# The memory's four key blocks in one run, self attention's small matmuls behind and inside the value blocks

### Which function is being tuned?

```python
a = p[:, :, 0] - lam * p[:, :, 1]                    # self attention, 4 heads
o_att = einsum("bhqk,bkhd->bqhd", a, v)
o_att = rms_norm(o_att, diff_subln) * (1 - lam_init)
...
u = causal_depthwise_conv(u, cc_dw) + cc_dw_b
o_cc = silu(layer_norm(u, cc_ln_g, cc_ln_b))
o_sc = gb * causal_depthwise_conv(gc * hs, sc_dw)
x = x + concatenate([o_att, o_cc, o_sc]) @ w_out
...
kv = rms_norm(mem, mem_norm) @ xa_wkv                # keys: blocks 0-3, values: blocks 4-7
```

### What does the change do?

TensorE multiplies the four key blocks one behind the other. The first group's transposes follow them; its value products and the second group's transposes stand between blocks 4 and 5. The second group's value products and the third group's transposes are put inside block 6, ahead of the variance product that was there already, and the third group's value products stay ahead of block 7. ScalarE and VectorE take their operations in an order that goes with it. No operation is added or dropped, but for one drain ahead of ScalarE's copy of the second tile.

```diff
@@ -941,37 +941,38 @@
                 k_hi(0)
                 split(l, "kv", 3)
                 k_hi(1)
+                split(l, "kv", 4)
+                k_hi(2)
+                split(l, "kv", 5)
+                k_hi(3)
                 aT_copy(0)
                 exp(1)
-                split(l, "kv", 4)
-                k_hi(2)
+                split(l, "kv", 6)
+                act.wait_ge(conv_dve.sem, conv_dve.at(l, "acc"))
+                A(a_hi[:, A_ATT, :], halves_sum[:, 0, :], ACT.Copy).then_inc(conv_act.sem, conv_act.one("acchi"))
+                exp(2)
+                aT_copy(1)
                 o_copy(0)
                 act.drain()
                 for h in range(HEADS):
                     last = A(on_sb[:, 0, h, :], o_sb[:, h, :], ACT.Square, accum_out=sso[:, 0, h:h + 1])
                 last.then_inc(att_act.sem, att_act.one("sso0"))
-                split(l, "kv", 5)
-                k_hi(3)
-                aT_copy(1)
-                exp(2)
-                act.wait_ge(conv_dve.sem, conv_dve.at(l, "acc"))
-                A(a_hi[:, A_ATT, :], halves_sum[:, 0, :], ACT.Copy).then_inc(conv_act.sem, conv_act.one("acchi"))
-                split(l, "kv", 6)
+                act.wait_ge(conv_dve.sem, conv_dve.at(l, "sq"))
+                A(a_hi[:, A_ATT + 2, :], halves_sum[:, 1, :], ACT.Copy).then_inc(conv_act.sem, conv_act.one("sqhi"))
+                split(l, "kv", 7)
+                aT_copy(2)
+                act.wait_ge(conv_dve.sem, conv_dve.at(l, "sc"))
+                A(a_hi[:, A_SC:A_SC + 2, :], accs[:, :, :], ACT.Copy).then_inc(conv_act.sem, conv_act.one("schi"))
+                v_hi(2)
                 act.wait_ge(att_pool.sem, att_pool.at(l, "ro0"))
                 for h in range(HEADS):
                     last = A(on_sb[:, 0, h, :], o_sb[:, h, :], ACT.Copy, scale=ro[:, 0, h:h + 1])
                 last.then_inc(att_act.sem, att_act.one("on0"))
-                split(l, "kv", 7)
-                act.wait_ge(conv_dve.sem, conv_dve.at(l, "sc"))
-                A(a_hi[:, A_SC:A_SC + 2, :], accs[:, :, :], ACT.Copy).then_inc(conv_act.sem, conv_act.one("schi"))
-                act.wait_ge(conv_dve.sem, conv_dve.at(l, "sq"))
-                A(a_hi[:, A_ATT + 2, :], halves_sum[:, 1, :], ACT.Copy).then_inc(conv_act.sem, conv_act.one("sqhi"))
-                v_hi(2)
-                aT_copy(2)
                 split(l, "out", 0)
                 act.wait_ge(conv_pe.sem, conv_pe.at(l, "var"))
                 A(std[:, :], VAR[:, 0:T], ACT.Sqrt, bias=eps[:, 0:1]).then_inc(conv_act.sem, conv_act.one("std"))
                 split(l, "out", 1)
+                act.drain()
                 o_copy(1)
                 act.wait_ge(conv_dve.sem, conv_dve.at(l, "norm"))
                 for c in range(2):
@@ -1465,26 +1466,26 @@
                                        ).then_inc(att_dve.sem, att_dve.one("lam"))
                 taps(range(22, 24))
                 combine(0)
+                split(l, "kv", 2)
                 kx_lo_part(0)
-                split(l, "kv", 2)
+                scores(2)
                 split(l, "kv", 3)
                 kx_lo_part(1)
-                scores(2)
-                combine(1)
+                taps(range(24, 26))
                 split(l, "kv", 4)
                 kx_lo_part(2)
-                taps(range(24, 26))
+                taps(range(26, 29))
                 split(l, "kv", 5)
-                taps(range(26, 31))
+                combine(1)
+                taps(range(29, 31))
                 V.tensor_tensor(acc[:, :, :], acc[:, :, :], acc2[:, :, :], ALU.add)
                 dve.drain()
                 V.tensor_tensor(halves_sum[:, 0, :], acc[:, 0, :], acc[:, 1, :], ALU.add
                                 ).then_inc(conv_dve.sem, conv_dve.one("acc"))
-                combine(2)
+                kx_lo_part(3)
                 dve.wait_ge(conv_act.sem, conv_act.at(l, "acchi"))
                 V.tensor_tensor(a_lo[:, A_ATT, :], halves_sum[:, 0, :], a_hi[:, A_ATT, :].bitcast(F32),
                                 ALU.subtract).then_inc(conv_dve.sem, conv_dve.one("acclo"))
-                kx_lo_part(3)
                 split(l, "kv", 6)
                 dve.wait_ge(conv_pe.sem, conv_pe.at(l, "mean"))
                 for c in range(2):
@@ -1494,12 +1495,13 @@
                 dve.drain()
                 V.tensor_tensor(halves_sum[:, 1, :], sq[:, 0, :], sq[:, 1, :], ALU.add
                                 ).then_inc(conv_dve.sem, conv_dve.one("sq"))
+                combine(2)
+                dve.wait_ge(conv_act.sem, conv_act.at(l, "sqhi"))
+                V.tensor_tensor(a_lo[:, A_ATT + 2, :], halves_sum[:, 1, :], a_hi[:, A_ATT + 2, :].bitcast(F32),
+                                ALU.subtract).then_inc(conv_dve.sem, conv_dve.one("sqlo"))
                 dve.wait_ge(conv_act.sem, conv_act.at(l, "schi"))
                 V.tensor_tensor(a_lo[:, A_SC:A_SC + 2, :], accs[:, :, :], a_hi[:, A_SC:A_SC + 2, :].bitcast(F32),
                                 ALU.subtract).then_inc(conv_dve.sem, conv_dve.one("sclo"))
-                dve.wait_ge(conv_act.sem, conv_act.at(l, "sqhi"))
-                V.tensor_tensor(a_lo[:, A_ATT + 2, :], halves_sum[:, 1, :], a_hi[:, A_ATT + 2, :].bitcast(F32),
-                                ALU.subtract).then_inc(conv_dve.sem, conv_dve.one("sqlo"))
                 split(l, "kv", 7)
                 vx_lo_part(2)
                 split(l, "out", 0)
@@ -2153,7 +2155,8 @@
                     M(bank[:, 0:T], mean_r[:, :], a_lo[:, k, :], start=False, stop=True
                       ).then_inc(conv_pe.sem, conv_pe.one(event))
 
-                BETWEEN = {5: lambda: moment("mean", A_ATT, MEAN), 6: lambda: moment("var", A_ATT + 2, VAR)}
+                BETWEEN = {5: lambda: moment("mean", A_ATT, MEAN),
+                           6: lambda: (pv(1), aT(2), moment("var", A_ATT + 2, VAR))}
 
                 def kv(i):
 
@@ -2182,15 +2185,13 @@
 
                 kv(0)
                 kv(1)
+                kv(2)
+                kv(3)
                 aT(0)
-                kv(2)
+                kv(4)
                 pv(0)
-                kv(3)
                 aT(1)
-                kv(4)
-                pv(1)
                 kv(5)
-                aT(2)
                 kv(6)
                 pv(2)
                 kv(7)
```

More of the change, by code:

```diff
@@ L375, in hymba_kernel @@
         conv_pe = signals("conv_pe", ["tokens", "mean", "var"])
-        conv_act = signals("conv_act", ["rsq", "sig", "sc0", "acchi", "schi", "sqhi", "std", "cchi"])
-        conv_dve = signals("conv_dve", ["gate", "u", "gb", "s", "sc", "acc", "acclo", "sq", "sclo", "sqlo", "norm", "cclo"])
+        conv_act = signals("conv_act", ["rsq", "sig", "sc0", "acchi", "sqhi", "schi", "std", "cchi"])
+        conv_dve = signals("conv_dve", ["gate", "u", "gb", "s", "sc", "acc", "acclo", "sq", "sqlo", "sclo", "norm", "cclo"])
         att_pe = signals("att_pe", "S0 S1 S2 aT0 pv0 aT1 pv1 aT2 pv2 oT0 oT1".split())
-        att_act = signals("att_act", ("q0 q1 k0 tokens k1 dist v elam exp0 kv0 kv1 aT0 exp1 kv2 o0 sso0 kv3 aT1 exp2 on0 kv4 aT2 o1 kv5 "
+        att_act = signals("att_act", ("q0 q1 k0 tokens k1 dist v elam exp0 kv0 kv1 kv2 kv3 aT0 exp1 exp2 aT1 o0 sso0 aT2 kv4 on0 o1 kv5 "
                                       "oT0 oT1").split())
-        att_dve = signals("att_dve", ("lam2 qlo0 qlo1 k0 k1 klo0 klo1 max0 max1 lam a0 kvlo0 kvlo1 max2 a1 kvlo2 a2 kvlo3 kvlo4 "
+        att_dve = signals("att_dve", ("lam2 qlo0 qlo1 k0 k1 klo0 klo1 max0 max1 lam a0 kvlo0 max2 kvlo1 kvlo2 a1 kvlo3 a2 kvlo4 "
                                       "sso1 kvlo5 on1 oT0 oT1").split())
```

### Where does the old version spend its time?

How to read it: one execution, slowest core, us unless ns; L and a number is a source line. 1 busy time by engine, 2 the same in 40 slices (tenths; PEclk the granted TensorE clock), 3 DMA queues, 4 the chain that set the end, 5 groups by cost and what they waited for, 6 DMA issues and landing times.

```text
span 1121.9 us, 20774 instructions
## 1 busy us (share of the span) xinstructions
PE 1112.1 (99%) x8828; PEld 1070.6 (95%) x8828; DVE 830.4 (74%) x1162; ACT 628.3 (56%) x871; POOL 18.0 (2%) x42
## 2 busy tenths in 40 slices
PE   9999999999999999999999999999999999999998
PEld 8999999999899999999999999999999999888886
DVE  7766667999978785655686675589998868866764
ACT  6554555556765654444574554474767756644454
POOL 1000000010000000000000000000100000000000
PEclk9999999999999999999999999999999999999999
DMA  7965654555454376555547655546546444666561
GB/s 269 325 213 188 220 170 175 188 188 185 156 173 164 113 235 223 174 198 193 202 158 247 221 179 194 192 151 208 169 155 221 155 146 150 195 198 209 185 195 52
DMA packets 69932, 211.25 MB, mean 188 GB/s; under 512 B 5072, under 2 KB 28240, under 8 KB 65232
## 3 DMA queue, kind: packets, MB, share of 16 engines
q1 hardware_dynamic: 68864, 209.19, 55.0%
q10 hardware_dynamic: 976, 0.73, 0.2%
HBM read 208.85 MB, written 1.05 MB: 187 GB/s over the span
## 4 chain that ended last, share of the span: by engine, by line
PE 93%; DVE 4%; ACT 1%; DVEq 1%; issue 0%; DMA 0%; ACTq 0%
PE G L1885 10%; PE G L1887 10%; PE G L1886 10%; PE G L1911 8%; PE D L1724 8%; PE D L1716 8%; PE D L1717 8%; PE G L1919 4%; DVE w_lo L1096 2%; PE D L1763 2%; PE D L1761 2%; PE D L1762 2%; PE D L1827 2%; PE D L1829 2%; PE D L1828 2%; PE G L1693 1%
## 5 line engine op out<-in xcount | busy, mean ns | idle before, releaser
L1096 DVE TENSOR_TENSOR w_lo<-w_raw,w_hi 128x2048 fp32r<-128x2048 f32 (+3 forms) x260 | 452.4, 1746 | 106.7 <-ACT w_hi L673 105.6
L673 ACT ACTIVATE w_hi<-w_raw 128x2048 fp32r<-128x2048 f32 (+3 forms) x260 | 383.3, 1481 | 163.6 <-PE G L1887 112.2
L1885 PE MATMUL G<-a,w_hi 128*128 128x256 f32 x990 | 273.7, 276 | 0.3 <-DVE w_lo L1096 0.3
L1887 PE MATMUL G<-a,w_lo 128*128 128x256 f32 x990 | 273.3, 276 | 0.0
L1886 PE MATMUL G<-a,w_hi 128*128 128x256 f32 x990 | 273.3, 276 | 0.0
L1885 PEld LDWEIGHTS G<-a,w_hi 128*128 128x128 f32 x990 | 185.8, 188 | 0.8 <-DVE w_lo L1096 0.5
L1886 PEld LDWEIGHTS G<-a,w_hi 128*128 128x128 f32 x990 | 185.8, 188 | 0.0
L1887 PEld LDWEIGHTS G<-a,w_lo 128*128 128x128 f32 x990 | 185.8, 188 | 0.0
L1717 PE MATMUL D<-hT_lo,w_hi 128*128 128x256 f32 x528 | 145.7, 276 | 0.0
L1716 PE MATMUL D<-hT_hi,w_hi 128*128 128x256 f32 x528 | 145.7, 276 | 0.0
L1724 PE MATMUL D<-hT_hi,w_lo 128*128 128x256 f32 x528 | 145.7, 276 | 0.0
(11 more groups left out here) (309 smaller groups left out, 2085.5 us busy)
## 6 DMA issues: line engine op xcount, KB each, us to landing
w_raw<-w_dram SPq DMA_DIRECT2D x116, 1024.0 KB, 5.0
w_raw<-w_dram SPq DMA_DIRECT2D x151, 512.0 KB, 5.2
m_raw<-memT_dram SPq DMA_DIRECT2D x2, 1024.0 KB, 8.6
w_raw<-w_dram SPq DMA_DIRECT2D x6, 256.0 KB, 5.7
w_raw<-w_dram SPq DMA_DIRECT2D x8, 128.0 KB, 4.4
vx<-mem_dram SPq DMA_DIRECT2D x1, 1024.0 KB, 11.2
out_dram<-vx SPq DMA_DIRECT2D x3, 256.0 KB, 2.2
m_raw<-x_dram SPq DMA_DIRECT2D x2, 256.0 KB, 4.6
```

The source lines that it names most:

```text
L673: A(w_hi[:, part_hi(i)], w_raw[:, part(i)], ACT.Copy).then_inc(s_hi, 1)
L1096: V.tensor_tensor(w_lo[:, part_lo(i)], w_raw[:, part(i)], w_hi[:, part_hi(i)].bitcast(F32), ALU.subtract).then_inc(s_lo, 1)
L1885: M(out, whi[:, w], a_hi[:, k, :], start=(k, u) == (0, 0), stop=False, skip_group_check=True)
L1887: last = M(out, wlo[:, w], a_hi[:, k, :], start=False, stop=k == KD - 1, skip_group_check=True)
```

### What were the times without the change?

| what | value |
|---|---|
| median of 3 runs | 1123.31 us (1123.18 to 1124.47) |
| the profiled execution | 1123.65 us, span 1121.9 us |
| TensorE matmul busy | 1112.1 us (99%) |
| VectorE busy | 830.4 us (74%) |
| ScalarE busy | 628.3 us (56%) |
| chain that ended last | TensorE 93%, VectorE 4%, ScalarE 1% |

### What did the forecast say?

The prediction took TensorE to bound the kernel, busy for 1112.1 of 1121.9 us. From 1123.3 us it subtracted 0.35 saved and added 2.4 of waits and 0.6 of later results: 1126.0 us, between 1123.2 and 1127.8.

### What happened to the run time?

About level: a run takes 0.29% more time than it did.

The changed kernel takes 1126.88 us (median of 8 runs, 1126.45 to 1130.15) against 1123.87 us of the kernel before in the same runs: a ratio of 1.0029, 95% interval 1.0020 to 1.0038. It is slower by 3.0 us. The profiled execution took 1126.65 us.

The account below looks back on a forecast made before the run.

Parts of the forecast that it names:

- TensorE bounds the kernel, so only its own saving and new waits count: Whole kernel: TensorE busy 1112.1 of 1121.9 us, hardly waiting where the change acts; time moves only by its saving and new waits.
- Two runs of small matmuls fewer save about 0.35 us in all, at 0.09 per run: TensorE, two layers: first step behind such a run takes 0.20 us, not 0.11; two runs fewer per layer save about 0.35.
- ScalarE's chain behind the transposes takes 10.2 us, TensorE reaches the product that needs it in 9.0, so it waits 1.2 us per layer: Third group's transposes to first output product: ScalarE needs 10.2 us, TensorE 9.0; wait about 1.2 us per layer, 2.4 summed.
- The last value block's low half and the second tile's transposed outputs come later, a few tenths per layer, 0.6 us in all: Last value block and second tile: both results come later, an estimated few tenths per layer, 0.6 us in the sum.
- The sum: Whole kernel: 1123.3 us before, minus 0.35 saved, plus 2.4 and 0.6 for waits and late results, gives 1126.0 us.
- It could end level if the wait shrank: ScalarE closes up or TensorE's path is longer; wait shrinks to some tenths, 1123.4 us; chance 0.40 for within 0.2%.

### Why was the prediction right, and which terms were off?

The main cause: the change puts the third group's transposes into value block 6 and leaves two ScalarE operations, the short convolution's high half and the first tile's scaling, behind the copy of their result. The second tile's copy, which the first output product needs, then ends at 300.51 us of the span, and TensorE stands. With only these two operations moved ahead of that copy, into 2.26 us in which ScalarE had idled, and TensorE's order as changed, the kernel took 1124.49 us in one set of runs and 1123.73 us in another, against 1126.88 us as changed and 1123.7 to 1123.9 before. With ScalarE's tail order alone in the kernel before it took 1123.80 us. Against the kernel before in the same runs that is 0.7 and 0.0 us in place of 3.0, so 2.3 to 3.0 of the 3.0 us lie in this chain, and it needs the late transposes to cost anything.

- *TensorE bounds the kernel, so only its own saving and new waits count.* Right. Its busy time is 1112.1 us before and 1112.7 after; three new waits per layer carry the loss.
- *Two runs of small matmuls fewer save about 0.35 us in all, at 0.09 per run.* The side was right, the size too small, and the reason does not hold. From the first key block to the third group's value products the first layer takes 41.95 us in place of 42.37 and the second 41.93 in place of 42.20, so 0.69 us in two. But value products with transposes right behind them take 0.89 us from start to start, where they took 0.81 with a block behind them (279.12 to 280.01 in the changed kernel, 294.26 to 295.07 before). So each of the two runs that were joined gives back 0.08 of its 0.09 us. Most of the gain is that TensorE steps faster through the blocks: in the first layer's third and fourth key blocks it does 38 matmuls in 4 us against 36, at the same granted clock of 1.00. Summed over the timelines of these stretches, an estimate, the steps inside the blocks account for about 0.35 us in the first layer and 0.2 in the second. All six traces with the new order of TensorE show the shorter stretch and both with the old order the longer, so it comes with the order; why was not tried.
- *ScalarE's chain behind the transposes takes 10.2 us, TensorE reaches the product that needs it in 9.0, so it waits 1.2 us per layer.* Right in mechanism, the wait somewhat too short. The chain took 10.06 us, from 290.45 to 300.51, and TensorE needs 8.96 where nothing waits; it took 10.44, from 290.18 to 300.62, so 1.48 us more. The difference to 1.2 is mostly that the chain begins 0.27 us behind the variance product, where the forecast let both begin at once. Of the 1.48 us TensorE spent 0.50 ahead of block 7 and 0.97 ahead of the first output product, and 0.07 more in the step behind: 3.1 us in two layers, where 2.4 was forecast.
- *The last value block's low half and the second tile's transposed outputs come later, a few tenths per layer, 0.6 us in all.* The forecast had no row for this, and the term was undersized. The wait for the low half adds nothing of its own: with the convolution's half alone ahead it was gone, and TensorE reached the first output product only 0.53 us sooner, about what the chain had become shorter (0.52). Only where the chain no longer waits does it count: with the scaling alone ahead the wait for the low half stayed and cost 0.50 us from start to start. The transposed outputs cost 0.53 and 0.52 us in the two layers, 1.05 in all, for an idle time of 0.26 each.
- *The sum.* Forecast -0.35 + 2.4 + 0.6 = 2.65 us; the traces give -0.69 + 3.10 + 1.05 = 3.46, and 3.0 were measured. Every term was too small, and the saving takes back part of what the waits add. That the forecast of 1126.0 us lies only 0.9 below the 1126.88 measured is in part luck: the sum is 0.8 short of what the traces give, but only 0.36 short of the medians' difference. The other 0.56 us is the median of before, 1123.31 in the runs at hand and 1123.87 in those beside the changed kernel.
- *It could end level if the wait shrank.* It did not. The wait is no accident of one run: the second layer shows the same idle times, 0.25, 0.75 and 0.26 us against 0.25, 0.77 and 0.26.

ScalarE's chain holds a table load of 1.28 us for the square root (it starts at 295.71), and the square root starts at 297.00, 1.29 us later. The Trainium skill's page "ScalarE: Activation LUTs", section "What ACT_TABLE_LOAD costs", gives about 1283 ns for the load and about 2.66 us with a drain. The trace agrees on the load; it shows no 1.4 us more in this chain, and the measurement decides.

What stays open: in the first set of runs the kernel with both operations moved was still 0.7 us above the one before, at an interval that begins at 1.0000, and level in the second. The scatter of TensorE's steps told below could make that difference, but no run separates it. Nor does any run bring the second tile's transposed outputs sooner, so it is not shown whether the new order would then be faster than the old one: they take back 0.4 us in each layer, about all that TensorE saves.

### What carries over to other kernels?

When work moves on the engine that sets the time, look at every other engine that stops for it: in its order, what stands behind the stop is late by as much, so whatever does not need the result belongs ahead of the stop. A chain that is late is cured as a chain; taking away one of its waits (the copy moved ahead of a weight split, 1127.12 us against 1126.88) only hands the time to the next. Price a wait from start to start, the step behind it included, and do not price a run of small matmuls by what stands behind it alone. Check the releaser that a profile names against the waits in the program when two engines finish in the same hundredth.

### What did the runs show of the hardware?

TensorE has two paces for the same stream at the same granted clock. The kernel with both operations moved was profiled twice; the rows give a stretch of the first layer, TensorE's busy time with its number of matmuls, then weight loads, VectorE, ScalarE, GpSimd, the granted clock, the DMA share and GB/s. First execution:

```profile
314.00:334.00 20.00, 20.00 (x179) 20.00 (x178) 15.68 (x23) 12.93 (x21) 0.00 (x0) 1.00 0.44 147
```

Second execution of the same program:

```profile
314.00:334.00 20.00, 20.00 (x172) 20.00 (x172) 15.49 (x23) 12.18 (x19) 0.00 (x0) 1.00 0.44 151
```

That is 4% fewer matmuls in 20 us, with TensorE busy throughout and the clock at its upper level, 2.4 GHz, in both; the DMA share is 0.44 in both as well. It is not that records are missing: from the first output product to the cross attention's first transposes the second execution took 47.54 us, the first 46.24. The kernel with only the convolution's half ahead ran at the slower pace in the output projection too, 36 matmuls in 4 us from 317 on, against 38 in the changed kernel.

In the first layer the kernel before has the slower pace in its third and fourth key blocks, behind the first group's transposes, and the changed kernel has not; these rows are of the kernel before and then of the changed one:

```profile
264.00:268.00 4.00, 4.00 (x36) 4.00 (x35) 3.77 (x15) 3.94 (x10) 0.00 (x0) 1.00 0.95 389
```

```profile
264.00:268.00 4.00, 4.00 (x38) 4.00 (x37) 4.00 (x6) 0.97 (x2) 0.00 (x0) 1.00 0.58 193
```

In these traces most of the longer slow stretches begin at a break in the stream, a run of transposes or a wait. What sets the pace was not tried; in the second pair of rows ScalarE and the DMA are busier at the slower pace, in the first pair they are not.
